# One-hots times the lower halves of the weights: from one VectorE operation to ScalarE, token by token

## The diff under test

The table `cur` keeps three values per pick instead of four (two sub-key numbers, the upper half of the weight); the lower halves are copied to a table of their own in f32. VectorE multiplies the one-hot with the upper halves only. ScalarE makes the product with the lower halves with one activation (copy, scale taken from the table per partition) for each token, eight per batch, one batch ahead of TensorE, and TensorE waits for a semaphore of these.

```diff
--- before.py
+++ after.py
@@ -1639,7 +1639,8 @@
     sub = region[:, 6656:7168].bitcast(F16).rearrange("p (n x) -> p n x", x=K * QUAD)
     si = si_of(region)
     picks = sb("picks", [128, 4, TD], F16)
-    cur = high("cur", [128, 2, NB, 4, BATCH], F16)
+    cur = high("cur", [128, 2, NB, 3, BATCH], F16)
+    lower = high("lower", [128, 2, SUB])
     acc = high("acc", [128, max(2 * DOTS_SUB, sum(DOTS_STEP))])
     wt = region[:, 0:2 * NK * SUB].rearrange("p (u j t) -> p u j t", u=2, t=SUB)
     ring = [P.h[:, GT + r] for r in range(RING)]
@@ -1653,8 +1654,8 @@
     u_t, hi_done, lo_done, summed, gelued = map(s, ("u_t", "hi", "lo", "summed", "gelued"))
     made, self_ok, shifted, exped, rows_ready, rows_t, picks_hi, picks_done = map(
         s, ("made", "self", "shifted", "exped", "rows", "rows_t", "picks_hi", "picks_done"))
-    cur_ready, onehot, scaled, w_summed, w_ready = map(
-        s, ("cur", "onehot", "scaled", "w_summed", "w"))
+    cur_ready, onehot, scaled, lowered, w_summed, w_ready = map(
+        s, ("cur", "onehot", "scaled", "lowered", "w_summed", "w"))
     Q_DENSE = 2
     W0 = GT + ND * Q_DENSE
     T_STEP = 4
@@ -1676,9 +1677,9 @@
 
         return x.rearrange("p c (e x) -> p e c x", x=32)
 
-    def over_n(x):
-
-        return x.rearrange("p x (q a t) -> p x q a t", a=1, t=PAIR).broadcast_to([128, 2, BATCH // PAIR, NK, PAIR])
+    def over_n(x, n):
+
+        return x.rearrange("p x (q a t) -> p x q a t", a=1, t=PAIR).broadcast_to([128, n, BATCH // PAIR, NK, PAIR])
 
     with nc.Block() as block:
         @block.gpsimd
@@ -1774,6 +1775,17 @@
                                      pw[:, q % 2].rearrange("p t j -> p j t"), ACT.Copy,
                                      scale=1.0 / G_SCALE).then_inc(w_ready, 1)
 
+            def lower_one_hots(i, v, c):
+
+                b = (i * 2 + v) * NB + c
+                e.wait_ge(w_summed, b * 2 + 2)
+                e.wait_ge(onehot, b + 1)
+                for t in range(BATCH):
+                    one = lambda x: hot[:, c % 2, x, t // PAIR, :, t % PAIR]
+                    last = nc.scalar.activation(one(3), one(1), ACT.Copy,
+                                                scale=lower[:, v, c * BATCH + t:c * BATCH + t + 1])
+                last.then_inc(lowered, 1)
+
             def quad(q, after_hi=lambda r: None):
                 for r in range(4):
                     hi(*at_block(q, r + 2))
@@ -1804,12 +1816,16 @@
                 quad(i * Q_DENSE + GT, lambda r: exponentials(i + GT) if r == 2 else None)
                 quad(i * Q_DENSE + (GT + 1), lambda r: copy_picks(i) if r == T_STEP + 2 - 4 else None)
             with e.Fori(0, Q_W) as i:
+                lower_one_hots(i, 0, 0)
                 for r in range(4):
                     hi(*at_block(i + W0, r + 2))
                     for n in range(ND_N):
                         gelu(*at_block(i + W0, r + 1), n)
                         if n == ND_N - 1:
                             store(*at_block(i + W0, r + 1))
+                        b = r * ND_N + n + 1
+                        if b < 2 * NB:
+                            lower_one_hots(i, b // NB, b % NB)
                         for q in range(2):
                             weights(i, r // 2, ((r % 2) * ND_N + n) * 2 + q)
                     if r % 2 == 1:
@@ -1966,12 +1982,11 @@
                 b = (i * 2 + v) * NB + c
                 e.wait_ge(w_summed, b * 2 + 2)
                 e.wait_ge(scaled, b + 1)
-                one, spots, parts = hot[:, c % 2], over_n(cur[:, v, c, 0:2]), over_n(cur[:, v, c, 2:4])
+                one, spots, parts = hot[:, c % 2], over_n(cur[:, v, c, 0:2], 2), over_n(cur[:, v, c, 2:3], 1)
                 numbers = iota[:].rearrange("p (x q n) t -> p x q n t", x=1, q=1).broadcast_to(list(spots.shape))
                 v_.tensor_tensor(one[:, 0:2], numbers, spots, ALU.is_equal).then_inc(onehot, 1)
                 e.wait_ge(onehot, b + 1)
-                v_.tensor_tensor(one[:, 2:4], one[:, 1:2].broadcast_to(list(parts.shape)), parts,
-                                 ALU.mult).then_inc(scaled, 1)
+                v_.tensor_tensor(one[:, 2:3], one[:, 1:2], parts, ALU.mult).then_inc(scaled, 1)
 
             def dot(m, r, before, dst):
 
@@ -2055,9 +2070,10 @@
                 for v in range(2):
                     n = i * 2 + v
                     v_.tensor_copy(cur[:, v].rearrange("p c x t -> p x c t"),
-                                   picks[:, :, bass.ds(n * SUB, SUB)].rearrange("p x (c t) -> p x c t", t=BATCH)
+                                   picks[:, 0:3, bass.ds(n * SUB, SUB)].rearrange("p x (c t) -> p x c t", t=BATCH)
                                    ).then_inc(cur_ready, 1)
-                    e.wait_ge(cur_ready, n + 1)
+                    v_.tensor_copy(lower[:, v], picks[:, 3, bass.ds(n * SUB, SUB)]).then_inc(cur_ready, 1)
+                    e.wait_ge(cur_ready, n * 2 + 2)
                     for u in range(2):
                         after_next = at_block(i + W0, 2 * v + u + 2)
                         turn(*after_next)
@@ -2100,6 +2116,7 @@
             def weights(n, c):
                 b = n * NB + c
                 e.wait_ge(scaled, b + 3)
+                e.wait_ge(lowered, b + 1)
                 for q in range(2):
                     e.wait_ge(w_ready, b * 2 + q + 1)
                     for t in range(QUAD):
```

## The computation

```python
def one(xb):
    q = (xb @ w_q).reshape(blk, PEER_HEADS, 2, PEER_DHALF)
    s = jnp.einsum('thpc,hpnc->thpn', q, keys32)
    sv, si = lax.top_k(s, PEER_TOPK)
    ...
    cs, ci = lax.top_k(cand, PEER_TOPK)
    eidx = jnp.take_along_axis(cidx, ci, axis=-1)
    g = jax.nn.softmax(cs, axis=-1)
    u = U[eidx]
    act = jax.nn.gelu(jnp.einsum('thkd,td->thk', u, xb))
    wgt = g * act
    return jnp.einsum('thk,thkd->td', wgt, V[eidx])
```

## Baseline

| | before |
|---|---|
| median of 3 runs | 3257.89 us (3253.79 to 3258.39) |
| profiled execution | 3255.99 us, its span 3254.3 us |
| PE busy, whole span | 3125.5 us (96%) |
| VectorE (DVE) busy, whole span | 2665.0 us (82%) |
| ScalarE (ACT) busy, whole span | 1001.1 us (31%) |
| 1400 to 1600 us: PE, DVE, ACT busy | 194.24, 194.14, 76.85 us of 200 |
| 1400 to 1600 us: granted clock, DMA share | 1.00, 0.97 |
| 1800 to 2000 us: PE, DVE, ACT busy | 195.93, 178.77, 58.61 us of 200 |
| f16 addition with 1024 results per partition (L1933), VectorE | 692 ns |

### Its profile

How to read it: one execution, slowest core, us unless ns; L and a number is a source line. 1 busy time by engine, 2 the same in 40 slices (tenths; PEclk the granted TensorE clock), 3 DMA queues, 4 the chain that set the end, 5 groups by cost and what they waited for, 6 DMA issues and landing times. The chain is left out here.

```text
span 3254.3 us, 50751 instructions
## 1 busy us (share of the span) xinstructions
PE 3125.5 (96%) x17340; PEld 2845.4 (87%) x17340; DVE 2665.0 (82%) x4848; ACT 1001.1 (31%) x1462; POOL 1085.1 (33%) x840
## 2 busy tenths in 40 slices
PE   7999998999789999999999999799999999999998
PEld 7999977999789999999999999688888888888877
DVE  5444543898989999999999986699999999999964
ACT  5545532112222222343333322222222222222242
POOL 1111110110255555444444463333333343333300
PEclk9999998999999999999999999899999999999999
DMA  4211142112499999999999998999999999999911
GB/s 119 62 53 51 47 145 78 37 44 64 163 321 290 282 291 284 302 321 326 330 322 318 329 361 292 335 368 345 363 345 362 344 357 352 360 347 356 339 50 59
DMA packets 405709, 806.62 MB, mean 248 GB/s; under 512 B 36192, under 2 KB 260080, under 8 KB 398192
## 3 DMA queue, kind: packets, MB, share of 16 engines
q0 software_dynamic: 110592, 402.70, 36.5%
q1 hardware_dynamic: 273136, 302.08, 28.3%
q10 hardware_dynamic: 21888, 100.67, 7.7%
HBM read 690.84 MB, written 114.50 MB: 247 GB/s over the span
## 5 line engine op out<-in xcount | busy, mean ns | idle before, releaser
L1516 POOL DMA_INDIRECT h<-in_peer_u,ga_rows x384 | 565.6, 1473 | 632.7 <-DVE ea_acc L1979 458.4
L158 PE MATMUL re_banks<-x_rest_hi,ea_uhi 128*128 128x384 f32 x2048 | 698.8, 341 | 41.7 <-DVE ea_ulo L1844 40.6
L160 PE MATMUL re_banks<-x_rest_hi,ea_ulo 128*128 128x384 f32 x2048 | 697.8, 341 | 0.0
L159 PE MATMUL re_banks<-x_rest_lo,ea_uhi 128*128 128x384 f32 x2048 | 691.1, 337 | 0.0
L1516 POOL DMA_INDIRECT eo_ring<-in_peer_v,ga_rows x384 | 406.9, 1060 | 685.3 <-DVE h L2299 626.2
L2299 DVE SCALAR_TENSOR_TENSOR h<-eo_ring,eo_share,h 128x1024 f32<-128x1024 f32 x384 | 491.2, 1279 | 0.0
L1979 DVE CUSTOM_DVE_ANT_0 h<-h,x_plain 128x1024 f32<-128x1024 f32 x384 | 454.3, 1217 | 28.0 <-DMA h<-in_peer_u,ga_rows 27.7
L158 PEld LDWEIGHTS re_banks<-x_rest_hi,ea_uhi 128*128 128x128 f32 x2048 | 386.8, 189 | 49.6 <-issue 40.2
L159 PEld LDWEIGHTS re_banks<-x_rest_lo,ea_uhi 128*128 128x128 f32 x2048 | 387.0, 189 | 0.0
L160 PEld LDWEIGHTS re_banks<-x_rest_hi,ea_ulo 128*128 128x128 f32 x2048 | 385.2, 188 | 0.0
L2224 ACT ACTIVATE eo_phi<-eo_prod 128x512 fp32r<-128x512 f32 x192 | 121.6, 634 | 788.0 <-DVE eo_prod L2273 710.5
(11 more groups left out here) (361 smaller groups left out, 5695.3 us busy)
## 6 DMA issues: line engine op xcount, KB each, us to landing
ea_raw<-in_peer_u SPq DMA_DIRECT2D x512, 128.0 KB, 6.2
x_region<-in_peer_v SPq DMA_DIRECT2D x128, 512.0 KB, 10.5
act_scratch<-ea_stage ACTq DMA_DIRECT2D x128, 384.0 KB, 4.8
w_scratch<-x_region ACTq DMA_DIRECT2D x24, 2048.0 KB, 9.9
x_region<-w_scratch SPq DMA_DIRECT2D x16, 1536.0 KB, 11.0
x_region<-act_scratch SPq DMA_DIRECT2D x16, 1536.0 KB, 15.2
eo_wt<-w_scratch SPq DMA_DIRECT2D x16, 1536.0 KB, 10.8
eo_at<-act_scratch SPq DMA_DIRECT2D x16, 1536.0 KB, 15.0
```

The source lines that it names most:

```text
L158: nc.tensor.matmul(out, w[0], x[0], start=first, stop=False)
L159: nc.tensor.matmul(out, w[0], x[1], start=False, stop=False)
L160: return nc.tensor.matmul(out, w[1], x[0], start=False, stop=last)
L1516: nc.gpsimd.indirect_dma_start(out=dst, out_offset=None, in_=table, in_offset=bass.IndirectOffsetOnAxis(ap=self.rows[:, m % GT, m // GT:m ...
```

## Measured

New time over old: 1.0131, so slower.

The changed kernel takes 3299.8 us in the median of four runs (3297.68 to 3299.82), the one before 3257.8 us. The ratio is 1.0131 with a 95% interval of 1.0118 to 1.0143: 42 us more, where 21 us less had been forecast.

The account below looks back on a forecast made before the run. VectorE was taken to bound the loop at 5.47 us a unit, TensorE close behind at 5.20; 0.27 us times 96 units is 25 us, counted as 21 for gaps that may stay, giving 3237 us, range 3224 to 3256.

Parts of the forecast that it names:

- What sets the pace: Loop from about 1350 to 1873 us: VectorE sets 5.47 us a unit, TensorE's own 5.20 caps the gain at 25 us.
- What VectorE saves: One-hot multiplication on VectorE: 1.225 us halved, 0.53 us a unit off, 0.04 added for the small copy.
- What ScalarE's activations cost: Eight small activations a unit on ScalarE: at most 2.2 us, from 0.27 us for a 128-element copy.
- Whether ScalarE has room: ScalarE in the loop: old work 2.2 us a unit, new activations and transfer issues make 4.6 of 5.2 us, which fits.
- The named way to a slower kernel: Activations of 0.37 us fill ScalarE, delaying PSUM copies; at 5.7 us a unit about 3280 us; no separate chance given.
- That the latency is hidden: Scaled one-hots in the loop are asked for one batch ahead, so their latency was claimed hidden; no cost counted.
- the old gaps at the turn: Gaps at the loop's turn that may stay, so 21 us was counted of the 25 us gain.
- Gathers too slow for a faster VectorE: Gathers, DMA engines already at 0.97, do not keep up with VectorE; called rather less likely, no size or chance given.

## Afterwards

### Why the prediction was wrong

**What sets the pace: right.** The forecast said that VectorE set the pace of the loop at 5.47 us per unit (one product of 24 matmuls and one batch of eight tokens), with TensorE's own 5.20 us close below, so that no more than about 21 to 25 us could be won. With the lower halves' work taken from VectorE and only one of eight activations left on ScalarE, the kernel took 3235.4 us against 3257.7: 22 us less, 5.21 us a unit, TensorE busy 200.00 of 200 us.

**What VectorE saves: right.** The half-size multiplication was put at 0.53 us less a unit; it went from 1225 to 692 ns. (The 0.69 us behind the forecast was read from an f16 addition that runs from 824 to 1314 us, in an earlier stage and not in this loop; it held here too.)

**What ScalarE's activations cost: nearly right.** They were put at up to 2.2 us a batch, 0.27 us each. Eight take 2.36 us until the next instruction starts. One alone lasts 444 ns, but in a row they overlap and start every 0.29 us ((2.49 - 0.43) / 7). So the nearness is partly luck: the 0.27 us was the duration of another activation, a copy out of PSUM, multiplied by eight with no overlap, and the longer duration and the overlap nearly cancel. The Trainium skill, ScalarE: Activation LUTs, section "What ACT_TABLE_LOAD costs", puts an activation with one operand read per partition at 280 ns plus 0.833 ns an element and lets neighbours overlap by about 93 ns. An estimate from that page is 387 ns alone and 294 ns in a row; the spacing agrees with the trace, the single duration lies under the trace's 444 ns, and there the measurement decides.

**Whether ScalarE has room: right, and no guard against the loss.** The sum of 4.6 of 5.2 us a unit came out: with the copies put ahead of the activations, ScalarE was idle for 1.09 us in one round of 10.39 us for two units, which leaves 4.65 us a unit for its own work and the issue of a store. With all 768 activations at their length, but reading a constant instead of the one-hots, so that ScalarE didn't wait for VectorE's comparison, the kernel took 3245.7 us and 5.34 us a unit. The named way to a slower kernel, activations so long that ScalarE would be full, is therefore not what happened, though the time did end on that side: ScalarE was busy 145.6 of 200 us and waited.

**That the latency is hidden: wrong, and this is the cause of the loss.** The forecast said that the scaled one-hots are asked for one batch ahead, so their latency doesn't count. It looked at TensorE's distance from them only. ScalarE does its instructions in the order of the program. In that order the activations of the next batch stand ahead of the copies that empty PSUM for TensorE, and ahead of the upper part of the next expert rows, for which VectorE waits before it compares for the next batch. So ScalarE waited for VectorE's one-hots (99.2 us from 1400 to 1850 us), VectorE for ScalarE's upper part (66.5 us), and TensorE for the copies (50.1 us ahead of its weight loads). The trace shows the closed sequence: lower part, comparison, eight activations, two copies, gelu, store, eight activations, two copies, upper part, lower part, about 11.3 us for two units, and about 12.3 us where the store of a finished table is issued too, against 10.4 us of TensorE. The loop took 5.92 us a unit instead of 5.47, and 0.455 x 96 = 44 us, close to the 42 us that were measured.

The main cause is thus the place of the activations in ScalarE's order, ahead of instructions for which VectorE and TensorE wait, and not that ScalarE had too much to do. With the two copies put ahead of the eight activations and nothing else changed the kernel took 3257.0 us instead of 3299.8; with the upper part put ahead of both it took 3259.8 us. Cutting the ring at the wait for the comparison, by letting the activations read a constant, gave 3245.7 us. The Trainium skill, Perfetto Trace Analysis, section "Tensor Engine Instruction (MATMUL, LD_WEIGHTS)", says that the execution queues of ScalarE, VectorE and GpSimd are strictly first in, first out; this trace agrees: the two copies began at 1527.81 us, right behind activations that had waited 2.05 us, and TensorE stood still for 2.01 us until they came.

**Why neither order alone gives the 22 us.** With the copies ahead, a round can be 10.39 us, as long as TensorE's two units, so it has no slack to make up a delay. At an iteration's turn, the step from one iteration to the next, two of TensorE's steps take 5.98 and 5.82 us instead of 5.20, both until eight activations end, and the whole loop runs at 5.46 us a unit; this is read from the trace and was not tested by itself. With the upper part ahead, the steps inside an iteration are 5.19 to 5.35 us, but at each turn the first activations come late and TensorE idles 2.01 us instead of 0.16. The turn also costs where the activations read a constant and did not wait for VectorE's comparison: one step of 6.06 us instead of 5.20, which at 11 turns is 9.5 us, nearly all of the distance from 3245.7 to 3235.4 us. The forecast had only the old gaps at the turn in its sum, and nothing for the first eight activations of an iteration. Whether both orders together, with the turn's first batch made earlier, would reach 3235 us wasn't tried.

**Gathers too slow for a faster VectorE: no.** This less likely way down was named as well. With TensorE at its own pace the DMA engines moved 342 GB/s at a share of 1.00, more than the 325 GB/s before, and nothing stopped. In the slower kernel the share was 0.86, at 304 GB/s.

### What to carry to other kernels

Before work is moved to an engine with free time, write down that engine's order of instructions around the new one: what stands behind it, who waits for that, and whether that someone makes the new instruction's input. If the path comes back to its start, add up the durations around it and compare the sum with the pace of the engine that bounds the loop; busy shares say nothing on it (here 73% and 83% on the two engines of the ring). An instruction that waits for another engine belongs behind those that others wait for, and the turn of a loop has to be counted on its own.

### What the runs showed of the hardware that was not expected

- Eight 128-element activations with a scale per partition took 2.36 us in a row, but one alone 444 ns: single durations overstate a row of them by nearly half (8 x 428 ns would be 3.4 us).
- The DMA traffic between 1400 and 1600 us rose to 342 GB/s at a share of 1.00 in the fastest kernel, and no engine had a recorded wait for a transfer in the loop; the 0.97 and 325 GB/s before were no limit.
- An idle time that the profile puts down to another engine can be the engine's own issue of a transfer: the 0.68 us before ScalarE's activations at 1529.92 are put down to TensorE, whose last small matmul had ended at 1529.56, and hold the 0.34 us issue of the store at 1529.40.
